# Differential scores of a two-layer trunk step in one fp32r pass on stacked high and low parts, units ordered head by head, and a rearranged first stage

**Profiler page.** One profiled execution on the slowest core, in us unless ns is written; L12 is line 12 of the kernel. 1 busy time (PEld: TensorE's weight loads), 2 busy tenths in 40 slices (PEclk: granted clock), 3 DMA queues, 4 the chain that ended last, 5 costly groups with the idle time before them and its releaser, 6 DMA issues.

```text
span 2894.3 us, 43679 instructions
## 1 busy us (share of the span) xinstructions
PE 2759.2 (95%) x17224; PEld 2479.3 (86%) x17224; DVE 1884.7 (65%) x2941; ACT 833.6 (29%) x1733; POOL 1434.7 (50%) x620
## 2 busy tenths in 40 slices
PE   7889899999999998999998989999999998999998
PEld 2348778898899998999997969798989998999998
DVE  6456677674455558888886578565454566765866
ACT  2542112303333115242242112312333214322422
POOL 0335323184444774656665604065433675556654
PEclk9879999999999999999999999999999999999998
DMA  5432234141111433323222226033111332222222
GB/s 217 143 104 84 95 124 147 63 122 51 49 54 58 156 97 98 121 86 121 86 81 85 92 67 223 19 127 89 54 54 47 129 121 59 81 81 81 81 81 80
DMA packets 80536, 275.33 MB, mean 95 GB/s; under 512 B 9003, under 2 KB 14763, under 8 KB 78156
## 3 DMA queue, kind: packets, MB, share of 16 engines
q1 hardware_dynamic: 48124, 168.77, 18.8%
q10 hardware_dynamic: 32208, 103.77, 10.3%
HBM read 248.91 MB, written 23.59 MB: 94 GB/s over the span
## 4 chain that ended last, share of the span: by engine, by line
PE 77%; DVE 11%; DVEq 3%; ACT 3%; DMA 2%; issue 2%; POOL 1%; POOLq 1%; ACTq 0%; SPq 0%
PE PS L606 31%; PE PS L946 11%; PE PS L1086 10%; PE PS L667 4%; PE PS L995 3%; PE PS L741 2%; PE PS L893 2%; DVEq L2108 1%; PE PS L616 1%; PE PS L967 1%; PE PS L877 1%; PE PS L707 1%; DVE bsum L2109 1%; DMA wraw<-in_w_strips 1%; PE PS L982 1%
## 5 line engine op out<-in xcount | busy, mean ns | idle before, releaser
L574 POOL TENSOR_SCALAR whi<-wraw 128x1024 fp32r<-128x1024 f32 x188 | 550.1, 2926 | 954.7 <-PE PS L606 479.7
L576 POOL TENSOR_TENSOR wlo<-wraw,whi 128x1024 fp32r<-128x1024 f32 x212 | 549.6, 2592 | 93.5 <-ACT whi L1375 64.3
L1673 DVE CUSTOM_DVE_ANT_0 adap<-ada,cond 128x1024 f32<-128x1024 f32 x176 | 312.7, 1777 | 34.3 <-DMA ada<-in_w_ada 13.4
L606 PE MATMUL PS<-hhi,whi 128*128 128x320 f32 x1152 | 265.0, 311 | 12.5 <-POOL wlo L576 12.2
L587 POOL TENSOR_TENSOR blo<-bsum,bhi 128x512 fp32r<-128x512 f32 x120 | 177.3, 1482 | 174.7 <-ACT bhi L1538 174.7
L606 PE MATMUL PS<-hlo,whi 128*128 128x320 f32 x1152 | 263.3, 310 | 0.0
L606 PE MATMUL PS<-hhi,wlo 128*128 128x320 f32 x1152 | 263.1, 309 | 0.0
L1444 ACT ACTIVATE dp<-PS,mx 128x640 f32<-128x640 f32 (+1 forms) x160 | 113.5, 710 | 366.7 <-DVE mx L1963 366.7
L2067 DVE SCALAR_TENSOR_TENSOR x<-PS,mod,x 128x128 f32<-128x128 f32 (+2 forms) x240 | 90.8, 432 | 178.1 <-PE PS L606 175.7
L606 PEld LDWEIGHTS PS<-hhi,whi 128*128 128x128 f32 x1152 | 192.9, 188 | 15.6 <-POOL wlo L576 13.1
L1086 PE MATMUL PS<-hhi,bhi 128*128 128x320 f32 x640 | 199.7, 312 | 4.8 <-DVE blo L2115 3.4
(11 more groups left out here) (334 smaller groups left out, 7134.4 us busy)
## 6 DMA issues: line engine op xcount, KB each, us to landing
wraw<-in_w_strips SPq DMA_DIRECT2D x292, 512.0 KB, 3.6
ada<-in_w_ada ACTq DMA_DIRECT2D x80, 512.0 KB, 4.8
spectra<-hst ACTq DMA_DIRECT2D x48, 256.0 KB, 2.0
cond<-conds ACTq DMA_DIRECT2D x7, 1024.0 KB, 7.2
hld<-spectra ACTq DMA_DIRECT2D x8, 768.0 KB, 5.0
hld<-spectra ACTq DMA_DIRECT2D x12, 512.0 KB, 3.5
part<-hacc ACTq DMA_DIRECT2D x8, 640.0 KB, 3.5
macc<-part ACTq DMA_DIRECT2D x8, 640.0 KB, 4.1
```

The source lines that it names most:

```text
L574: nc.gpsimd.tensor_scalar(hi, raw, 1.0, None, ALU.mult)
L576: nc.gpsimd.tensor_tensor(lo, raw, hi, ALU.subtract).then_inc(w_split, 1)
L606: ins = pe.matmul(out[:, h, :], w[:, kt, :], mv[:, h * HALF:(h + 1) * HALF], start=start and m == 0, stop=stop and m == 2)
L1673: ins = V.tensor_tensor_reduce(adap[s][:, :], ada[s][j][:, :], cond[s][:, c, :], 1.0, 0.0, ALU.mult, ALU.add, mraw[:, 2 * m + c:2 * m + c ...
```

**Starting point.**

| what | before |
|---|---|
| time, median of three runs (lowest to highest) | 2901.3 us (2898.98 to 2901.45) |
| the profiled execution: its own time, its span | 2896.09 us, 2894.3 us |
| PE busy | 2759.2 us (95%) |
| VectorE, ScalarE, GpSimd busy | 1884.7, 833.6, 1434.7 us |
| mean granted TensorE clock | 0.974 of full speed |
| 0 to 160 us (first stage): PE busy, clock | 132.24 us, 0.90 |
| 790 to 850 us (differential units of layer 0): PE, VectorE, ScalarE busy, clock | 60.00, 30.27, 18.49 us, 1.00 |

**Reference program.**

```python
def diff_attention(q, k, v, lam, lam_init, subln):
    B, L, H = q.shape[:3]
    scale = DA_HEAD_DIM ** -0.5
    def block(qb):
        s = jnp.einsum('qbhid,bkhid->bhiqk', qb, k).astype(jnp.float32) * scale
        p = jax.nn.softmax(s, axis=-1)
        a = (p[:, :, 0] - lam * p[:, :, 1]).astype(v.dtype)
        return jnp.einsum('bhqk,bkhd->qbhd', a, v)
    o = map_query_blocks(block, q)
    o = rmsnorm(o, subln) * (1 - lam_init)
    return o.reshape(B, L, H * DA_V_DIM)
```

```python
    h_full = jnp.concatenate([h_fwd, jnp.zeros((1, HY_ORDER, HY_WIDTH), f32), h_bwd[1:][::-1]], axis=0)
    h_full = h_full / jnp.sum(jnp.abs(h_full), axis=0, keepdims=True)
```

**Modification.** The scores of a map become one fp32r product over all 128 rows. A stacked tile holds, in four groups of 32 rows, the high part of q twice, its low part, and zeros; the tile of k holds high, low, high and zeros in the groups that meet them. ScalarE copies the high parts from the group of the head's map into two groups, VectorE writes the low parts, into another group than it reads. Two sets of tiles serve two heads in turn; heads 0 and 1 are stacked before the first unit and the rest during units. One tile lies on the rotary tables, which are loaded again for the second layer. The units run head by head, the context block first in each head, with 4 merge steps in a context unit and 39 in the four latent ones. The cached keys stand in `dak` behind the others. The second maps' probabilities share one buffer. In the first stage VectorE adds the four latent tiles of absolute taps before TensorE sums over rows, ScalarE's absolute values are issued in pieces among the spectra, and the last filter's absolute values are VectorE's, between squares; the last two sums come one behind the other.

```diff
...
-        daq = at("daq", 71, [128, KB, T])
-        dak = at("dak", 81, [128, KB, T])
+        daq = at("daq", 70.5, [128, KB, T])
+        dak = at("dak", 80.5, [128, KB, T + C])
...
         yda_lo = at("yda_lo", 81, [128, KB, T], F32R)
-        dav = at("dav", 91, [128, NT, BW])
-        dao = at("dao", 111.5, [128, NT, BW])
-        dcv = at("dcv", 121.5, [128, BW])
-        dckb = at("dckb", 123.5, [128, KB, 512])
-        dp1 = [at(f"dp1{i}", 131.5 + 5 * i, [128, 640]) for i in range(2)]
-        dp2 = [at(f"dp2{i}", 134 + 5 * i, [128, 640]) for i in range(2)]
-        dpt = at("dpt", 141.5, [128, 5, 128])
-        dsw = at("dsw", 141.5, [128, L])
-        draw = [at(f"draw{i}", 131.5 + 2.5 * i, [128, T]) for i in range(2)]
-        dosq = at("dosq", 131.5, [128, NT, BW])
-        hsig = [at(f"hsig{i}", 144 + 2.5 * i, [128, T]) for i in range(2)]
-        hacc = at("hacc", 149, [128, 2, T])
+        dstk = [[at(f"dstk{i}{m}", 92.5 + 3 * (2 * i + m), [128, T + C], F32R) if 2 * i + m < 3 else
+                 nc.alloc_sbuf_tensor_at("dstk11", [128, T + C], F32R, offset=off_rope) for m in range(2)] for i in range(2)]
+        dstq = [[at(f"dstq{i}{m}", 144.75 + 2.5 * (2 * i + m), [128, T], F32R) for m in range(2)] for i in range(2)]
+        dvo = at("dvo", 111.5, [128, NT, BW + 64])
+        dav, dao = dvo[:, :, 64:BW + 64], dvo[:, :, 0:BW]
+        dcv = at("dcv", 122.75, [128, BW])
+        dp1 = [at(f"dp1{i}", 124.75 + 2.5 * i, [128, 640]) for i in range(2)]
+        dp2 = [at("dp2", 129.75, [128, 640])] * 2
+        dpt = at("dpt", 132.25, [128, 5, 128])
+        draw = [at(f"draw{i}", 144.75 + 2.5 * i, [128, T]) for i in range(2)]
+        dsw = at("dsw", 149.75, [128, L])
+        dosq = at("dosq", 124.75, [128, NT, BW])
...
         def steps_before(n):

-            return 8 + min(4 * n, 32) + max(0, (312 * (min(n, 40) - 8)) // 32)
+            h, qb = divmod(min(n, 40), NT)
+            return 8 + 43 * h + (4 + 39 * (qb - 1) // 4 if qb else 0)

...
@@ -709,12 +710,11 @@

             def filter_norm(lay, o):
                 pe.wait_ge(s_l1in, 2 * lay + o + 1)
-                for seg, tiles in enumerate(((0,), (1, 2, 3, 4))):
+                for seg in range(2):
                     for c in range(KB):
                         col = 16 * lay + 8 * o + 4 * seg + c
-                        for i in tiles:
-                            ins = pe.matmul(PS[:, 7, col:col + 1], tabs[:, 0, i, c * 128:(c + 1) * 128],
-                                            ones[:, 0:1], start=(i == tiles[0]), stop=(i == tiles[-1]))
+                        ins = pe.matmul(PS[:, 7, col:col + 1], tabs[:, lay * o, seg, c * 128:(c + 1) * 128],
+                                        ones[:, 0:1], start=True, stop=True)
                 ins.then_inc(s_l1, 1)

             def filter_spectra(lay, o, half):
@@ -762,13 +762,13 @@
             filter_norm(0, 1)
             filter_spectra(1, 0, 1)
             filter_spectra(1, 1, 0)
-            filter_norm(1, 0)
             for h in range(2):
                 norm_sums(0, h)
             filter_spectra(1, 1, 1)
+            filter_norm(1, 0)
+            filter_norm(1, 1)
             for h in range(2):
                 norm_spread(0, h)
...
@@ -952,32 +951,31 @@

                 def da_scores(n):

-                    qb, h = n // HEADS, n % HEADS
-                    ch = h // 2
-                    r1, r2 = (slice(64 * (h % 2) + 32 * m, 64 * (h % 2) + 32 * m + 32) for m in range(2))
-                    q1, q2 = (daq[r, ch, qb * 128:qb * 128 + 128] for r in (r1, r2))
+                    h, qb = divmod(n, NT)
+                    if qb == 0:
+                        pe.wait_ge(s_dlo, nth(lay, s_dlo, 2 * h + 2))
                     if n >= 1:
                         pe.wait_ge(s_dp, nth(lay, s_dp, n))
                     else:
-                        pe.wait_ge(s_dve, nth(lay, s_dve, 5))
-                    if qb == 0:
-                        pe.matmul(PS[:, 1, 0:128], q1, dak[r1, ch, 0:C], start=True, stop=True)
-                        pe.matmul(PS[:, 2, 384:512], q2, dak[r2, ch, 0:C], start=True, stop=True).then_inc(s_ds, 1)
-                        return
-                    pe.matmul(PS[:, 0, :], q1, dak[r1, ch, C:T], start=True, stop=True)
-                    pe.matmul(PS[:, 2, 0:384], q2, dak[r2, ch, C + 128:T], start=True, stop=True)
-                    pe.matmul(PS[:, 1, 384:512], q2, dak[r2, ch, C:C + 128], start=True, stop=True)
-                    q = daq[:, ch, qb * 128:qb * 128 + 128]
-                    k = dckb[:, ch, 256 * (h % 2):256 * (h % 2) + 256]
-                    pe.matmul(PS[:, 1, 0:128], q, k[:, 0:128], start=True, stop=True)
-                    pe.matmul(PS[:, 2, 384:512], q, k[:, 128:256], start=True, stop=True).then_inc(s_ds, 1)
+                        pe.wait_ge(s_nve, nth(lay, s_nve, NT + 5))
+                    for m in range(2):
+                        q, k = dstq[h % 2][m][:, qb * 128:qb * 128 + 128], dstk[h % 2][m]
+                        first = DA_COL + DA_MAP * m
+                        if qb == 0:
+                            ins = pe.matmul(PSF[:, first + L:first + L + C], q, k[:, 0:C], start=True, stop=True)
+                        else:
+                            border = 512 * (m + 1) - first
+                            for lo, hi in ((0, border), (border, L + 128)):
+                                ins = pe.matmul(PSF[:, first + lo:first + hi], q, k[:, C + lo:C + hi],
+                                                start=True, stop=True)
+                    ins.then_inc(s_ds, 1)

                 def da_turn(n):
...
@@ -1188,16 +1186,18 @@
                     A(hid[lay][0:HID, :], farg[0:HID, :], ACT.Sin)
                     A(hid[lay][HID:128, 0:256:128], farg[HID:128, 0:256:128], ACT.Sin).then_inc(s_fsin, 1)

-            def taps_abs(lay, o):
-
-                u = 2 * lay + o
-                act.wait_ge(s_hev, 10 * u + 10)
-                if u:
-                    act.wait_ge(s_l1, u)
-                for d in range(2):
-                    A(tabs[:, d, 0, :], ctaps[:, o, d, :], ACT.Abs)
-                    ins = A(tabs[:, d, 1:NT, :], taps[:, o, d, :, :], ACT.Abs)
-                ins.then_inc(s_abs, 1)
+            def taps_abs(u, piece):
+
+                if piece == 0:
+                    act.wait_ge(s_hev, 10 * u + 10)
+                    if u:
+                        act.wait_ge(s_l1, u)
+                    for d in range(2):
+                        A(tabs[:, d, 0, :], ctaps[:, u % 2, d, :], ACT.Abs)
+                    return
+                ins = A(tabs[:, piece - 1, 1:NT, :], taps[:, u % 2, piece - 1, :, :], ACT.Abs)
+                if piece == 2:
+                    ins.then_inc(s_abs, 1)

             def pool_load(k):
                 act.dma_start(pada[:, :], a["w_ada"][0, POOL_M[k]]).then_inc(s_pin, 16)
...
-                    elif u in (1, 2) and n == 11:
-                        taps_abs(u // 2, u % 2)
+                    if (u, n) in ABS_AT:
+                        taps_abs(*divmod(ABS_AT.index((u, n)), 3))
...
@@ -1409,39 +1407,71 @@
                       ACT.Copy).then_inc(s_nyhi, 1)

                 act.wait_ge(s_yna, nth(lay, s_yna, 5))
...
                     ada_load(3, KD * lay + k, (lay, 2 * KD + k))
                 act.wait_ge(s_lamv, nth(lay, s_lamv, 1))
                 A(lamt[:, 66:68], lamt[:, 64:66], ACT.Exp).then_inc(s_lame, 1)
+                def quadrants(h, m):
+
+                    own = 2 * (h % 2) + m
+                    return [slice(32 * ((own + i) % 4), 32 * ((own + i) % 4) + 32) for i in range(4)]
+
+                def stack_zero(h):
+
+                    for m in range(2):
+                        rest = quadrants(h, m)[3]
+                        for st in (dstq[h % 2][m], dstk[h % 2][m]):
+                            n = st.shape[1]
+                            A(st[rest, :], ones[rest, 0:1].broadcast_to([32, n]), ACT.Copy, scale=0.0)
+
+                def stack_high(h, m):
+
+                    own, second, third, _ = quadrants(h, m)
+                    if h >= 2 and m == 0:
+                        act.wait_ge(s_ds, nth(lay, s_ds, NT * (h - 1)))
+                    q, k = daq[own, h // 2, :], dak[own, h // 2, :]
+                    A(dstq[h % 2][m][own, :], q, ACT.Copy)
+                    A(dstq[h % 2][m][second, :], q, ACT.Copy)
+                    A(dstk[h % 2][m][third, :], k, ACT.Copy)
+                    A(dstk[h % 2][m][own, :], k, ACT.Copy).then_inc(s_dhi, 1)
+
                 for n in range(8):
-                    act.wait_ge(s_dq, nth(lay, s_dq, n + 1))
+                    act.wait_ge(s_nq, nth(lay, s_nq, 8 + n + 1))
                     if n >= 2:
                         act.wait_ge(s_drope, nth(lay, s_drope, n - 1))
                     A(halves(draw[n % 2][:, :]), pair((n + 3) % 4), ACT.Copy,
                       scale=-DA_SCALE if n < 4 else 1.0).then_inc(s_dqe, 1)
                     if n in (4, 6):
```

(160 more changed lines are left out.)

30 lines of the change are left out of this document (14 added, 16 removed).

**Outcome.** Run time went down by 1.6%.

The changed kernel takes 2852.0 us (median of four runs, 2850.32 to 2857.47) against 2900.14 us before in the same comparison: ratio 0.9841, 95% interval 0.9822 to 0.986. That is 48 us less, and the interval lies wholly under 1. The profiled execution took 2850.32 us, its span is 2848.5 us, 45.8 us under the 2894.3 us of before.

What follows compares the result with a forecast made beforehand. In the differential stage TensorE was taken to set the pace. Savings of 75 us minus losses of 27 us gave about 48 us saved: 2852 us predicted, range 2826 to 2874, chance of faster 0.93.

Steps and rivals of the forecast that it cites:

- Score slots: Differential stage: scores take 0.6 us instead of 1.6, saving 61 us in 64 latent units, about 2 in 16 context units.
- Hand-over: Differential stage: the wait ahead of a latent unit's score products on TensorE stays the same.
- First stage: Filter sums fall from 80 products to 32, absolute values move forward onto VectorE at some cost; 12 us saved.
- The start of the units: Before the first unit: twelve or so ScalarE stacking copies per layer, modulation dots queued behind; about 6 us a layer lost.
- Head order: Context units: a full unit's softmax stands behind only four merge steps; 0.7 us lost for each of 16, 11 us.
- Late tanh of the gates: Units of the differential stage: late sigmoids cost 4 us.
- The strongest case against the forecast: 24 stacking units: four copies (3 us) ahead of the sigmoids hold gate banks, 72 us; about 2925 us; chance of slower 0.04.
- The waits that the forecast left out: Latent units: the prediction said VectorE waited 1.18 us for the scores, so it can take them earlier.

**Why the time fell by 48 us, and which terms of the forecast were off.**

The forecast was 2852 us, and 2852.0 us was measured. That it came so near is luck: it was a sum of gains of 75 and losses of 27 us, several terms were off, one group of waits was left out, and the errors cancelled.

The main cause is the score products. In the units of the differential stage they held TensorE 1.53 us for each latent unit as fp32 and hold it 0.60 us as four fp32r products; with the context units that is 31.7 us a layer, 63.5 in all. With the old scores put back and the stacking out, everything else as changed, the kernel took 2886.0 us, 0.9984 of the kernel before on its chip, where the changed kernel took 0.9841 and 0.9868 on two others. The two differential stages were 33.7 us longer together: 63.5 us of score slots and 7 us of slower hand-over, less 36 us of waits that the stacked scores bring. In the timeline of the changed kernel the products take their place in the row of merge products without a gap:

```profile
...
716.87 0.31 PE L945 MATMUL PS<-hhi,whi 128*128 128x320 f32 x1
717.02 0.31 PE L945 MATMUL PS<-hlo,whi 128*128 128x320 f32 x1
717.17 0.31 PE L945 MATMUL PS<-hhi,wlo 128*128 128x320 f32 x1
717.31 0.74 PE L969 MATMUL PS<-dstk,dstq 128*128 128x384 f32 x4
717.89 0.31 PE L945 MATMUL PS<-hhi,whi 128*128 128x320 f32 x1
718.04 0.31 PE L945 MATMUL PS<-hlo,whi 128*128 128x320 f32 x1
718.18 0.31 PE L945 MATMUL PS<-hhi,wlo 128*128 128x320 f32 x1
```

Point by point:

- **Score slots, forecast 63 us saved.** 63.5 us. The fp32r width (0.15 us for 320 columns, read from the spacing of the merge products) times four held.
- **Hand-over, taken as unchanged in the forecast.** What passes between the last merge product and the scores fell from 0.17 to 0.08 us a unit, 3.5 us a layer: 7 us more saved.
- **First stage, forecast 12 us saved.** It held as far as the runs can tell. The kernel before with only the new first stage was 13.8 us faster (ratio 0.9935 to 0.9973, so 8 to 19 us). In the one pair of profiles the first strip product starts 16.0 us earlier, and by the seven profiles with the new stage 12 to 19 us. The sums of the last two filters went from 16.5 to 3.6 us and off the end of the chain, where VectorE's dot products and a 5.4 us transfer of their weights now stand.
- **The start of the units, forecast 6 us a layer lost.** 7.1 us a layer, but by a path that was only in part the one forecast. The forecast counted some twelve stacking copies on ScalarE ahead of the first unit. There are 24 a layer, 16 copies and 8 fills with zeros of 0.72 to 0.85 us each, and ScalarE was then idle for 9.28 us: the path runs over VectorE. In the changed kernel's timeline:

```profile
624.41 0.84 ACT L1439 ACTIVATE dstk<-dak 32x768 fp32r<-32x768 f32 x1
...
627.50 3.05 DVE L2001 TENSOR_TENSOR dstk<-dak,dstk 32x768 fp32r<-32x768 f32 x1
...
632.89 1.23 DVE L1709 CUSTOM_DVE_ANT_0 adap<-ada,cond 128x1024 f32<-128x1024 f32 x1
...
634.53 1.09 ACT L1461 ACTIVATE dvo<-PS 128x512 f32<-128x512 f32 x2 [9.28 <-DVE mraw L1709]
...
637.23 0.66 PE L965 MATMUL PS<-dstk,dstq 128*128 128x128 f32 x2 [3.38 <-ACT dvo L1461]
...
641.85 0.42 DVE L2032 TENSOR_REDUCE mx<-PS 128x2 f32<-128x256 f32 x1
...
643.23 0.92 PE L969 MATMUL PS<-dstk,dstq 128*128 128x384 f32 x4 [2.30 <-ACT dp L1474]
```

  VectorE's stacking subtractions, one of them 3.05 us long, put off its dot products. The copy of the values, and with it the first unit's scores, waits behind a weight transfer that one of these must first set free, and the first maximum, and with it the second unit's scores, behind all of them. With the old scores and no stacking the wait was 0.3 us.
- **Head order, forecast 0.7 us for each of 16 context units, 11 us.** Over-sized: with the old scores and no stacking, head order makes 3.7 us a layer, 7.4 us in all or 0.46 us for each context unit.
- **Late tanh of the gates, forecast 4 us.** 3.8 us (waits of 4.9 us in the changed kernel, 1.1 us before, and 1.1 us with the stacking in the units left out). The strongest case against the forecast, every group of copies on ScalarE holding the gate banks for its length, 72 us in all, did not come: TensorE waited for a tanh four times in the whole kernel. The copies lie behind the exponentials, where ScalarE has time: in one stacking unit they ran from 678.92 to 682.10 us, the tanh behind them ended at 682.42, and the next maximum, without which ScalarE could not go on, at 682.24.
- **The waits that the forecast left out.** It took VectorE to be early enough, since in one unit it waited 1.18 us for the scores. In the kernel before VectorE waited for the scores ahead of 58 of the 64 latent maxima, 82.8 us in all; in the changed kernel ahead of 35, 16.8 us in all. The shorter unit and the stacking subtractions have used up that time. While GpSimd subtracts high from raw weights for the next strip, VectorE's steps on two tensors in SBUF stand still. The kernel before had this too: the step that computes the coefficient of the second map (durations in ns, min/median/max) already took up to 1.63 us, and TensorE waited for the difference of the maps only once, 0.2 us.

```profile
L1971 DVE SCALAR_TENSOR_TENSOR coef<-sums,rsum,lamt x80: 218/220/1630, 655.2 to 2255.8; 128x1 f32<-128x1 f32 x80
```

  The changed kernel's timeline, at two places:

```profile
848.42 2.69 POOL L577 TENSOR_TENSOR wlo<-wraw,whi 128x1024 fp32r<-128x1024 f32 x1
848.88 3.04 DVE L2001 TENSOR_TENSOR dstk<-dak,dstk 32x768 fp32r<-32x768 f32 x1
...
858.50 2.38 POOL L577 TENSOR_TENSOR wlo<-wraw,whi 128x1024 fp32r<-128x1024 f32 x1
858.69 2.21 DVE L2040 SCALAR_TENSOR_TENSOR coef<-sums,rsum,lamt 128x1 f32<-128x1 f32 x1 [0.43 <-issue]
860.98 0.89 DVE L2045 SCALAR_TENSOR_TENSOR dp<-dp,coef,dp 128x640 f32<-128x640 f32 x1
...
861.92 0.33 PE L980 MATMUL PS<-ident,dp 128*128 128x128 f32 x1 [1.57 <-DVE dp L2045]
```

  The coefficient takes 0.22 us alone and took 2.21 us here; the difference of the maps came that much later, and TensorE's transposes waited 1.57 us. A stacking subtraction of 0.95 us took 3.04 us in the same way, and the steps behind it, the next maximum among them, were late. These waits come to 11 us a layer ahead of the transposes and PV, 22 us in all; without the tanh's share, which was forecast, 18 us. With the stacking in the units left out 8.5 us a layer of them went, with GpSimd's subtraction in the merge strips replaced by a one-input step 7.5, and with both 10.6. So about half, 5.4 us, comes only where stacking and GpSimd's subtraction meet; 3.1 us comes with the stacking alone, 1.9 of it the tanh, and 2.1 us with the subtraction alone.

The sum by the traces: 63.5 and 7 us of the scores and 16 of the first stage are saved, 14 us are lost at the two starts, 29 us to the waits ahead of transposes and PV (25.5 for 10.8 a layer) and 1 us in the transposes' slots, and the other stretches are 4 us shorter: 46 us, against spans of 2894.3 and 2848.5 us. The forecast's losses of 27 us were really 43 plus 1, and its gains of 75 us were 87, without the 4 us of the other stretches. No experiment explains those; in the kernel before with only the new first stage, where their code is that of before, they were 6 us shorter, so they may be no more than the spread from run to run.

The waits for the tanh stayed at 4.9 us with GpSimd's subtraction replaced and fell to 1.1 us in both runs without stacking in the units; no run parted ScalarE's copies from VectorE's stacking subtractions. How much of the head order's 3.7 us stems from the few merge steps of a context unit and how much from the shared buffer of the second maps was not tried.

**What to carry to other kernels.**

Where TensorE sets the pace, a product's slot is worth its full time, and it can be read from the spacing of starts on either side of it. But price the engines around it at the new pace: list the steps between the slot and the next one that TensorE waits for, and see how much time to spare each loses when the unit shortens and new work is put on the same engines. Look there for steps that are sometimes long: the coefficient's median of 220 ns with a maximum of 1630 ns, in the kernel before, named a step that something else holds, and it came onto the path as the slack went.

**What the runs showed of the hardware.**

VectorE's steps with two or more inputs from SBUF that began while GpSimd's two-input subtraction ran were held until about its end, whatever their own size: the coefficient of 128x1 elements began at 858.69 and ended at 860.90 us, GpSimd's subtraction at 860.88. The maximum, whose one input is in PSUM, was not: it took 1.48 to 1.49 us in all 64 latent units, seven of them begun while a subtraction ran. The Trainium skill, SBUF — State Buffer, "SBUF: two separate sides", says that a VectorE step with two SBUF inputs and a GpSimd step that reads SBUF take turns on a shared pair of ports, and that the one that starts first has it for its whole instruction. The trace agrees with this rule of the Trainium skill for GpSimd's subtraction.

For GpSimd's one-input step the trace does not agree. Of 16 coefficient steps in the changed kernel that met such a step of about 2.8 us alone, none took more than 0.95 us, and with only one-input steps in the merge strips the longest was 0.99 us. Those held began within the first 0.3 us of the one-input step and ended 1.72 to 1.73 us before it did; those that began 1.2 us or more after its start took their usual 0.22 us. There the measurement decides: the one-input step held VectorE only over about its first microsecond.
